# Where a three-block kernel puts its residual scalings and its weight rounding

**Profiler page.** The page is one execution under the profiler, slowest core; times in us unless marked ns, Lnnn a source line. Parts: engine busy times, 40 slices in busy tenths (PEclk is TensorE's granted clock), DMA queues, the critical chain, the costliest instruction groups (busy, mean ns, idle before and its releaser), DMA issues.

```text
span 2639.4 us, 30667 instructions
## 1 busy us (share of the span) xinstructions
PE 2589.4 (98%) x12784; PEld 2154.8 (82%) x12784; DVE 1100.5 (42%) x1547; ACT 894.5 (34%) x1371; POOL 996.1 (38%) x404
## 2 busy tenths in 40 slices
PE   6999999999999999999999999999999999999999
PEld 5888888777888888878888988888888888888887
DVE  5626254454532325745354354211164555512113
ACT  4222234565422223422224333222252333423324
POOL 1445444221444444445453434444430000444442
PEclk8999999999999999999999999999999999999999
DMA  7645343111343434534453325233232221233232
GB/s 250 227 165 197 122 156 128 65 60 37 119 136 119 136 127 138 190 128 177 142 181 101 106 71 173 90 101 98 84 96 64 64 64 49 80 99 99 92 99 76
DMA packets 249088, 310.56 MB, mean 118 GB/s; under 512 B 7356, under 2 KB 228301, under 8 KB 248950
## 3 DMA queue, kind: packets, MB, share of 16 engines
q1 hardware_dynamic: 245962, 304.94, 34.8%
q10 hardware_dynamic: 2988, 3.66, 0.4%
HBM read 306.46 MB, written 4.74 MB: 118 GB/s over the span
## 4 chain that ended last, share of the span: by engine, by line
PE 94%; DVE 3%; issue 1%; ACT 1%; DMA 1%; POOL 0%; SPq 0%; DVEq 0%; ACTq 0%
PE bank L1794 20%; PE bank L1789 20%; PE bank L1790 20%; PE bank L1806 5%; PE bank L1807 5%; PE bank L1811 5%; PE bank L1772 2%; PE bank L1717 2%; PE bank L1773 1%; PE bank L1774 1%; PE bank L1821 1%; PE bank L1822 1%; PE bank L1823 1%; PE bank L1634 1%; PE bank L1654 1%
## 5 line engine op out<-in xcount | busy, mean ns | idle before, releaser
L756 POOL TENSOR_TENSOR w_lo_t<-w_raw,w_hi_t 128x1024 fp32r<-128x1024 f32 (+1 forms) x400 | 995.9, 2509 | 1618.3 <-ACT w_hi_t L909 1618.2
L909 ACT CAST w_hi_t<-w_raw 128x1024 fp32r<-128x1024 f32 (+1 forms) x432 | 424.9, 1032 | 706.2 <-PE bank L1794 591.5
L1789 PE MATMUL bank<-h_hi,w_hi_t 128*128 128x512 f32 x1648 | 642.1, 390 | 0.0
L1790 PE MATMUL bank<-h_lo,w_hi_t 128*128 128x512 f32 x1648 | 641.2, 389 | 0.0
L1794 PE MATMUL bank<-h_hi,w_lo_t 128*128 128x512 f32 x1648 | 415.1, 391 | 0.0
L1789 PEld LDWEIGHTS bank<-h_hi,w_hi_t 128*128 128x128 f32 x1648 | 309.4, 188 | 64.4 <-issue 0.5
L1790 PEld LDWEIGHTS bank<-h_lo,w_hi_t 128*128 128x128 f32 x1648 | 309.3, 188 | 64.1 <-issue 0.2
L1794 PEld LDWEIGHTS bank<-h_hi,w_lo_t 128*128 128x128 f32 x1648 | 309.3, 188 | 63.9
L1343 DVE SCALAR_TENSOR_TENSOR scr<-scr,cact 128x1024 f32<-128x1024 f32 x112 | 254.9, 2276 | 80.0 <-DMA scr<-in_ada_w 72.1
L1789 PE MATMUL bank<-act_hi,w_hi_t 128*128 128x512 f32 x720 | 280.3, 389 | 0.3 <-DVE x L1515 0.2
L1790 PE MATMUL bank<-act_lo,w_hi_t 128*128 128x512 f32 x720 | 280.1, 389 | 0.0
(11 more groups left out here) (255 smaller groups left out, 3396.3 us busy)
## 6 DMA issues: line engine op xcount, KB each, us to landing
scr<-in_ada_w SPq DMA_DIRECT2D x128, 512.0 KB, 6.8
w_raw<-in_ffn_wg SPq DMA_DIRECT2D x44, 1024.0 KB, 5.4
w_raw<-in_ffn_wu SPq DMA_DIRECT2D x44, 1024.0 KB, 5.4
w_raw<-in_ffn_wd SPq DMA_DIRECT2D x32, 1024.0 KB, 5.1
w_raw<-in_mlp_w SPq DMA_DIRECT2D x32, 1024.0 KB, 5.4
w_raw<-in_hgrn_w_in SPq DMA_DIRECT2D x16, 1024.0 KB, 5.5
w_raw<-in_ffn_wd SPq DMA_DIRECT2D x16, 768.0 KB, 4.5
w_raw<-in_attn_w_qkv SPq DMA_DIRECT2D x12, 1024.0 KB, 5.2
```

The lines of the kernel that those rows point to most:

```text
L756: nc.gpsimd.tensor_tensor(w_lo_t[:, t % 2, k], w_raw[:, t % 2, k], w_hi_t[:, t % 2, k].bitcast(F32), ALU.subtract).then_inc(w_lo, 1)
L909: act.copy(w_hi_t[:, slot, k], w_raw[:, slot, k]).then_inc(w_hi, 1)
L1789: pe.matmul(dst, w, blk(m_hi, kb), start=kb == 0, stop=False)
L1790: pe.matmul(dst, w, blk(m_lo, kb), start=False, stop=False)
```

**Starting point.**

| what | value |
|---|---|
| median of 3 runs | 2642.69 us |
| the profiled execution, its own time | 2641.25 us |
| its span in the trace | 2639.4 us |
| TensorE (PE) busy | 2589.4 us, 98% |
| VectorE (DVE) busy | 1100.5 us, 42% |
| ScalarE (ACT) busy | 894.5 us, 34% |
| GpSimd (POOL) busy | 996.1 us, 38% |
| mean granted clock of TensorE | 0.993 |

**Task.**

```python
for i in range(2):                                   # first block
    h = modulate(rms_norm(x, ln_ffn1[i]), sh1, sc1)
    x = x + 0.5 * g1 * swiglu(h, ffn1_wg[i], ffn1_wu[i], ffn1_wd[i])     # 1024 -> 2816 -> 1024
    h = modulate(rms_norm(x, ln_mix[i]), sh2, sc2)
    mix = diff_attention(h, ...) if i == 0 else spatial_gating(h, ...)   # each ends in "@ w_o"
    x = x + g2 * mix
    h = modulate(rms_norm(x, ln_ffn2[i]), sh3, sc3)
    x = x + 0.5 * g3 * swiglu(h, ffn2_wg[i], ffn2_wu[i], ffn2_wd[i])
    x = rms_norm(x, ln_out[i])
# second block
x = x + hgrn2_mixer(rms_norm(x, norm_mix), ...)      # a gated recurrence, ends in "@ w_out"
x = x + relu(rms_norm(x, norm_mlp) @ w1) ** 2 @ w2
out = rms_norm(x, norm_final)
```

**Modification.** The residual scalings of layer 1 stand behind the first three pairs, as three, three and two blocks, and none behind the fourth. In the projections with `early`, only the first tile's rounding still stands ahead of the squares; those of the second and third tile go behind them.

```diff
@@ ScalarE, "down"
                     for t in range(3 if op.last else 4):
-                        if op.early:
-                            conv(t % 2, nxt + t)
+                        if op.early and t == 0:
+                            conv(0, nxt)
                         if op.last:
                             for b in range(2):
                                 square(op.n0, 2 * t + b, op.x0 + 2 * t + b + 1, op.pre, pres)
                                 if op.then == "final":
                                     gained(ops[-1], 2 * t + b, slice(0, S))
-                        if not op.early:
+                        if not (op.early and t == 0):
                             conv(t % 2, nxt + t)
@@ VectorE, "up"
                         if pre_norm and op.t0 == pre_norm.t0:
-                            scale_x(pre_norm, (2 * i, 2 * i + 1))
+                            scale_x(pre_norm, range(3 * i, min(3 * i + 3, DB)))
```

**After the run.** Change in run time: -0.47%.

| | before | after |
|---|---|---|
| median | 2640.94 us (5 runs, 2639.78 to 2643.36) | 2628.57 us (5 runs, 2628.06 to 2629.88) |
| ratio after / before | | 0.9953, 95% interval 0.9942 to 0.9964 |
| span of the profiled execution | 2639.4 us | 2628.1 us |

The kernel is faster by 12.4 us, 0.47%.

A forecast was written before the change was run, and what follows sets the result against it. TensorE is busy for 98% of the span, so only its gaps can be won. Terms 3.3 + 2.5 + 4 + 1 = 10.8 us, of which 9.7 kept: predicted 2633 us, range 2629 to 2638.

The forecast's parts named there:

- The scalings: Layer 1's first down projection: with scalings done a pair earlier, a 3.3 us wait and 2.5 us of low clock go.
- The two output projections: Last tile of attention's and the recurrence's output: squares first gives about 2 us back at each, 4 together.
- the later second rounding: Feared for the slower side: last output tile waits for its low weights, with new stops, giving 2646 us; slower 0.03.
- the clock's share: Behind the recurrence's gap, clock 0.75 for 6.7 us: up to 1.7 us more to win, of which one was counted.
- the deduction: On the sum of all terms: 10.8 us lowered to 9.7, since part of a wait may return.

**Why the direction and the mechanisms were right and the size was too small.**

**What the whole change does.** The kernel took 2628.57 us after it and 2640.94 before, 12.4 us less. The main cause is three gaps of TensorE, 3.31, 2.34 and 2.22 us long, that closed to 0.3 us or less each, and the low clock that followed two of them in the profile (0.51 over 5.0 us and 0.75 over 6.7 us, 1.00 in both places after). The gaps are 7.9 us and the low clock 3.8, together 11.6 in the two profiles. The prediction said 2633 us, with a range of 2629 to 2638: the time came out 0.4 us below that range.

**The scalings (predicted 5.8 us, measured 5.6).** This step held. The first unit of layer 1's first down projection waits until the count of x updates shows seven of the eight residual scalings, and the seventh stood behind the last pair. With the scalings alone moved the kernel took 2635.39 us; the wait of 3.31 us went, and the granted clock of 0.51 over the next 5.0 us with it: from the last pair to the first output block 9.99 us instead of 15.61. With one scaling left behind the last pair, and the seventh ahead of it, that stretch took 9.98 us. So not VectorE's work there, but the seventh's place in the order is what counts. The two more scalings behind the first pairs cost TensorE nothing: it has no wait in those pairs.

**The two output projections (predicted 2 us each, and 1 us of clock; measured 2.3 and 3.7).** The mechanism held. An early rounding by ScalarE woke GpSimd just ahead of two adds on VectorE, each of two operands in SBUF, and the pair took 4.33 us instead of 1.48. With GpSimd alone held back until the adds were through, and ScalarE's order untouched, the kernel took 2633.96 us, the adds 1.49 us, and the waits of 2.34 and 2.22 us fell to 0.3 us or less. With only the third tile's rounding moved behind the squares it took 2633.89 us, and the stretches over the two outputs were as short as with the whole change (30.06 and 26.88 us, against 30.07 and 26.88; 32.38 and 30.58 before), so the later second rounding, which the prediction feared, neither helped nor harmed. The Trainium skill, "SBUF — State Buffer", section "SBUF: two separate sides", says that VectorE with two SBUF inputs and a GpSimd instruction that reads SBUF share a port pair as an exclusive lock: whoever comes second is blocked for the whole of the other's instruction. The trace agrees: an add that takes 0.69 us alone took up to 2.88 us, 2.2 us more, which is a little under one of GpSimd's instructions of 2.4 us, while VectorE's adds to x with one operand in PSUM (L1515) took 0.74 to 0.75 us, all hundred of them. The longest add before:

```profile
2257.00 2.88 DVE L1278 TENSOR_TENSOR ssq<-ssq,sq 128x512 f32<-128x512 f32 x1
```

**The step that failed: the sum was marked down where no row spoke for it.** The terms added up to 10.8 us, and the prediction kept 9.7, "since part of a wait may return". No part of a wait returned: the three places gave 11.6 us in the profiles. Behind the recurrence's gap the clock's share was put at up to 1.7 us and booked as 1; it was 1.5 (that stretch is 3.7 us shorter, 2.2 of it the gap). The two gaps were booked at 2 us each and gave 2.3 and 2.2. The scalings gave 0.2 us less than booked. So 1.1 us of the shortfall is the deduction, 0.5 the clock and 0.5 the two gaps, less 0.2 for the scalings: 1.9 of the 2.7 us between the 12.4 us measured and the 9.7 us kept.

**The baseline.** The 9.7 us were taken off 2642.69 us, the median of three runs that lay 3.6 us apart. Five runs gave 2640.94, and 25 runs beside the kernels with parts of the change 2641.16. So about 1.75 us of the distance between 2633 and 2628.57 is the starting point. Off 2640.94 us the 11.6 us of the three places give 2629.3, still inside the range; the last 0.8 us, which the medians show and the profiles don't, carried the time past its lower end.

**What stays open.** The medians differ by 12.4 us (12.6 with the 25 runs) and the two profiled executions by 11.4 (their spans by 11.3). Which executions were profiled accounts for most of that distance: the one after the change took 2629.88 us, the slowest of its five and 1.3 us above their median, the one before 2641.25 us, 0.3 us above its own. Where it lost the 1.3 us is not shown, as the other four have no trace. One candidate is the start: attention's last head begins at 656.02 us in it, and at 654.45 to 655.81 us in the five other kernels' profiles, though no change touches what lies ahead of it. Another is a low clock that the profile of the kernel before happened to lack: behind the gap at the end of attention's output it granted full clock, while in the two kernels with only the scalings moved, where that gap is still 2.35 us, the clock fell to 0.79 over 8.0 us and the stretch took 33.9 us instead of 32.4. A gap that is closed can't bring this on. How often the kernel before has it was not measured, so both are arguments and not shown. Why a low clock follows some gaps and not others of the same length is open too.

**What to carry to other kernels.**

Where TensorE is busy for 98% of the time, list its gaps one by one, and price each with the low clock that follows it: here three gaps of 7.9 us stood for 11.6 us. When a wait is on a counting semaphore, find the instruction that fills the count and move that one; the work behind it may stay where it is, as long as it is done before its own readers come. And a rounding that is off the critical path still wakes GpSimd: place it so that GpSimd doesn't start just ahead of VectorE's adds that TensorE waits for.

**What the runs showed of the hardware that was not expected.**

The low clock behind a gap is not the same from one execution to the next, even with the same gap. Behind 3.31 us of idle TensorE the granted clock over the next 5.0 us was 0.51 in the kernel before and 0.70 with the third rounding alone moved (12 and 16 matmuls); from the last pair to the first output block it took 15.61 and 14.74 us, and 14.94 with GpSimd held back. Behind 2.34 us it stayed at full clock in one kernel, and behind 2.35 us it fell to 0.79 over 8.0 us in two others, at a price of 1.5 to 1.6 us. The lower of the clock's two levels is 1.2 GHz, half of the 2.4 GHz of the full one. So the price of a gap read from one profile can be off by 0.9 us or by 1.5.

A tiny instruction was held up too. The `TENSOR_SCALAR` of 128x8 elements at L1362 took 2.13 us in the kernel before, beside GpSimd, and 0.17 us after, where GpSimd started later (first the kernel before, then after):

```profile
1157.41 2.13 DVE L1362 TENSOR_SCALAR half<-mod 128x8 f32<-128x8 f32 x1
...
1151.86 0.17 DVE L1362 TENSOR_SCALAR half<-mod 128x8 f32<-128x8 f32 x1
```
